# Output projection in passes of 4, 2, 1 and 1 tiles, with the seventh tile's norm, transposes and router inside the last pass

### What does this kernel compute?

```python
# D_MODEL = 2048, 4 groups of 4 experts, top-1 group, top-2 experts in it
merged = sigmoid(gate_a) * y_a + sigmoid(gate_b) * y_b
x = x + merged @ w_out                       # the output projection
h = rms_norm(x, g_ffn)
grp_prob = softmax(t @ w_router_group)       # t: rows of h
exp_logits = einsum('td,gde->tge', t, w_router_expert)
# top-1 group, top-2 experts in it, weights from both softmaxes
hid = silu(einsum('td,edf->tef', t, w_gate_e)) * einsum('td,edf->tef', t, w_up_e)
x = x + einsum('tef,efd->td', hid * combine, w_down_e)
```

### What was edited?

The third pass (tiles 6 and 7) becomes two passes of one tile each, so the column groups are gone through once more, and five more of them are loaded. The work for tiles 0 to 5 is spread over the 24 matmul groups of the second and third pass and no longer over 31. Tile 6 is normed after the first matmul group of the last pass, its transposes stand behind the third to sixth, and its router behind the eighth; it uses the buffers that tile 5 used. Tile 7 alone follows. GpSimd's first loads of expert weights wait for tile 6's router too.

```diff
--- before.py
+++ after.py
@@ -537,7 +537,7 @@
     bank_free = {}
     adds = {}
     slot_of = {}
-    wo_seq = list(range(8)) + [0, 1, 2, 3, 4] + [5, 6, 7, 0, 1]
+    wo_seq = list(range(8)) + [0, 1, 2, 3, 4] + [5, 6, 7, 0, 1] + [2, 3, 4, 5, 6]
 
     def put(kind, **f):
         f["kind"] = kind
@@ -557,12 +557,12 @@
         assert adds[t][1] == 8
         same = t > 0 and buf == (0 if t <= 4 else 1) and t != 4
         square_free = {4: [("h2_turn", 16), ("h2_bf", 4)], 6: [("router_mm", 4)]}.get(t, [])
-        h2f_free = [("h2_turn", 4 * t), ("h2_bf", t)] if same else [("wo_mm", 64)] if t >= 6 else []
+        h2f_free = [("h2_turn", 4 * t), ("h2_bf", t)] if same else [("wo_mm", 64)] if t == 7 else []
         put("h2_norm", t=t, buf=buf, adds=adds[t][0], square_free=square_free, h2f_free=h2f_free)
 
     def turn(t, q4, buf, bank):
-        same = t in (1, 2, 3, 5)
-        h2T_free = [("router_mm", t)] if same else [("wo_mm", 64)] if t >= 6 else []
+        same = t in (1, 2, 3, 5, 6)
+        h2T_free = [("router_mm", t)] if same else [("wo_mm", 64)] if t == 7 else []
         put("h2_turn", t=t, q4=q4, buf=buf, bank=bank, free=free(bank), h2T_free=h2T_free)
         bank_free[bank] = ("h2T_act" if q4 % 2 == 0 else "h2T_dve", 2 * t + q4 // 2 + 1)
 
@@ -592,10 +592,10 @@
     side.append(lambda: router_back(5, 7))
     nside = len(side)
     slot_no = 0
-    for pas, (t_lo, t_hi) in enumerate(((0, 4), (4, 6), (6, 8))):
+    for pas, (t_lo, t_hi) in enumerate(((0, 4), (4, 6), (6, 7), (7, 8))):
         nb = 8 if pas == 0 else 4
         for ci in range(8):
-            cg = (ci + (0, 5, 2)[pas]) % 8
+            cg = (ci + (0, 5, 2, 7)[pas]) % 8
             slot = slot_of[cg]
             for t in range(t_lo, t_hi):
                 no = n["mm"]
@@ -606,24 +606,26 @@
                 adds[t] = (no + 1, adds.get(t, (0, 0))[1] + 1)
                 if pas >= 1:
                     slot_no += 1
-                    while side and nside - len(side) < slot_no * nside / 31.0:
+                    while side and nside - len(side) < slot_no * nside / 24.0:
                         side.pop(0)()
+            if pas == 3 and ci == 0:
+                norm(6, 1)
+            if pas == 3 and 2 <= ci < 6:
+                turn(6, ci - 2, 1, 4 + ci % 2)
+            if pas == 3 and ci == 7:
+                router(6, 1, 6)
             if ci < 5:
                 load_wo(slot)
             if pas == 0 and ci < 4:
                 put("load_x1", t=4 + ci)
     while side:
         side.pop(0)()
-    norm(6, 2)
-    norm(7, 3)
+    norm(7, 2)
+    router_back(6, 7)
     for q4 in range(4):
-        turn(6, q4, 2, q4)
-    for q4 in range(4):
-        turn(7, q4, 3, q4)
-    router(6, 2, 4)
-    router(7, 3, 5)
-    router_back(6, 6)
-    router_back(7, 7)
+        turn(7, q4, 2, q4)
+    router(7, 2, 5)
+    router_back(7, 4)
     return plan
 
 
@@ -1851,8 +1853,8 @@
             convert(e, what, j)
         w.wait_ge(sem["wo_mm"], 64)
         w.wait_ge(sem["merged"], 32)
-        w.wait_ge(sem["router_mm"], 6)
-        w.wait_ge(sem["h2_bf"], 6)
+        w.wait_ge(sem["router_mm"], 7)
+        w.wait_ge(sem["h2_bf"], 7)
         for i in range(9):
             if i == 7:
                 w.wait_ge(sem["h2_scaled"], 8)
```

### Where does the old version spend its time?

The page is one execution under the profiler, slowest core; times in us unless marked ns, Lnnn a source line. Parts: engine busy times, 40 slices in busy tenths (PEclk is TensorE's granted clock), DMA queues, the critical chain, the costliest instruction groups (busy, mean ns, idle before and its releaser), DMA issues.

```text
span 1794.1 us, 29712 instructions; the slowest of 8 cores (1776.1 to 1794.1 us)
## 1 busy us (share of the span) xinstructions
PE 1576.2 (88%) x11198; PEld 1030.3 (57%) x11198; DVE 773.7 (43%) x1211; ACT 678.4 (38%) x1148; POOL 143.3 (8%) x282
## 2 busy tenths in 40 slices
PE   2787888999999899899999999999579898998995
PEld 2453445656656665544444446888466666666762
DVE  4654444343433333221211222244417665765775
ACT  4665565655565465811111110133212332223221
POOL 0010202002002100011111100001010010010100
PEclk9897898999999999999999999999889999999998
DMA  9559996998998999647777735334489799697995
GB/s 247 207 81 114 118 118 97 115 113 114 114 116 107 116 114 123 165 112 127 129 137 129 118 71 167 121 118 120 82 179 243 182 214 251 158 226 195 224 253 215
DMA packets 56353, 266.96 MB, mean 149 GB/s; under 512 B 9360, under 2 KB 9616, under 8 KB 48080
## 3 DMA queue, kind: packets, MB, share of 16 engines
q0 software_dynamic: 27168, 152.06, 59.2%
q1 hardware_dynamic: 29040, 112.92, 18.8%
HBM read 408.61 MB, written 73.40 MB: 269 GB/s over the span
## 4 chain that ended last, share of the span: by engine, by line
PE 72%; DVE 10%; DMA 6%; issue 6%; ACT 4%; DVEq 0%; ACTq 0%; another core or an unknown queue 0%; SPq 0%
PE psum L983 13%; PE psum L1110 12%; PE psum L1214 7%; PE psum L1130 6%; PE psum L1116 6%; PE psum L995 6%; PE psum L1227 5%; DMA arena<-wbf 5%; DVE arena L1762 3%; PE psum L1090 3%; PE psum L1063 2%; PE psum L1179 2%; DVE arena L1722 2%; PE psum L1150 2%; ACT arena L1316 1%
## 5 line engine op out<-in xcount | busy, mean ns | idle before, releaser
L983 PE MATMUL psum<-arena 128*128 128x512 bf16 x1072 | 275.4, 396 | 4.3 <-DMA arena<-win 2.2
L1214 PE MATMUL psum<-arena 128*128 128x224 bf16 x2048 | 219.9, 261 | 14.7 <-DMA arena<-wbf 10.4
L1110 PE MATMUL psum<-arena 128*128 128x512 bf16 x1024 | 226.2, 379 | 0.0
L1214 PEld LDWEIGHTS psum<-arena 128*128 128x128 bf16 x2048 | 197.8, 99 | 46.9 <-issue 19.3
L1356 ACT ACTIVATE arena<-psum 128x512 bf16<-128x512 f32 x320 | 174.1, 572 | 77.4 <-PE psum L1063 63.6
L1110 PEld LDWEIGHTS psum<-arena 128*128 128x128 bf16 x1024 | 100.2, 98 | 120.6
L983 PEld LDWEIGHTS psum<-arena 128*128 128x128 bf16 x1072 | 104.4, 101 | 113.1 <-issue 29.1
L1516 DVE SCALAR_TENSOR_TENSOR arena<-psum,arena 64x512 bf16<-64x512 f32 (+1 forms) x121 | 90.6, 749 | 148.5 <-ACT arena L1325 147.6
L1762 DVE TENSOR_TENSOR arena<-psum,arena 128x1024 f32<-128x1024 f32 x128 | 149.8, 1220 | 6.4 <-PE psum L1239 5.0
L1227 PE MATMUL psum<-arena 128*128 128x512 bf16 x512 | 124.2, 394 | 18.7 <-DVE arena L1744 7.1
L1440 ACT ACTIVATE arena<-psum,arena 64x512 bf16<-64x512 f32 x128 | 87.3, 682 | 124.2 <-PE psum L1227 123.4
(11 more groups left out here) (166 smaller groups left out, 1807.5 us busy)
## 6 DMA issues: line engine op xcount, KB each, us to landing
wbf<-wexp POOLq DMA_DIRECT2D x108, 512.0 KB, 47.2
arena<-wbf SPq DMA_DIRECT2D x108, 512.0 KB, 12.6
arena<-wexp POOLq DMA_DIRECT2D x84, 512.0 KB, 10.5
arena<-win POOLq DMA_DIRECT2D x58, 512.0 KB, 10.8
arena<-xs SPq DMA_DIRECT2D x24, 1024.0 KB, 11.3
arena<-wobf SPq DMA_DIRECT2D x18, 1024.0 KB, 5.9
wobf<-wo POOLq DMA_DIRECT2D x8, 1024.0 KB, 64.3
arena<-wup POOLq DMA_DIRECT2D x16, 512.0 KB, 12.1
```

The source lines that it names most:

```text
L983: r = e.matmul(PS(s["bank"], 0, s["width"]), lhsT=wslot[slot][:, k, :], rhs=rhs, start=(k == 0), stop=(k == 15))
L1110: r = e.matmul(PS(bank), lhsT=wt[:, k, :], rhs=hTo[:, k, tl:tl + 512], start=(k == 0), stop=(k == 15))
L1214: r = e.matmul(PS(bank, f * 256, f * 256 + 4 * CAP), lhsT=Wv[:, k, :], rhs=X[:, k, e4 * 4 * CAP:(e4 + 1) * 4 * CAP], start=(k == 0), stop= ...
```

### How fast was the old version?

| what | before |
|---|---|
| median of the executions | 1798.14 us |
| the profiled execution | 1795.76 us |
| span of its slowest core (core 1) | 1794.1 us |
| spans of all cores | 1776.1 to 1794.1 us |
| TensorE busy | 1576.2 us (88%) |
| VectorE busy | 773.7 us (43%) |
| ScalarE busy | 678.4 us (38%) |
| output projection's matmuls (L1130), 1024 | 1094.7 us to 1245.9 us of the span |
| TensorE busy from 1153 to 1246 us | 90.28 of 93 us, granted clock 0.98 |
| TensorE busy from 1246 to 1264 us | 12.84 of 18 us, granted clock 0.91 |
| share of the 16 DMA engines busy, 1153 to 1246 us | 0.32 |

### Did it help?

New time over old: 1.0032, so close to no change.

The kernel before took 1797.8 us and the changed one 1803.92 us (medians of 20 executions each). The ratio of the undisturbed executions is 1.0032, with a 95% interval of 1.0019 to 1.0045, so the change costs 3.4 to 8.1 us.

A forecast was written before the change was run, and what follows sets the result against it. TensorE was taken to bound the projection while loads keep up. Terms -3.2 + 1.8 + 0.7 + 2.7 + 0.6 gave +2.6 us, about 2 us after overlap: 1800.2 us, range 1796.0 to 1804.8.

The forecast's parts named there:

- tile 6's transposes ahead of the last matmul: Last pass: tile 6's four steps of transposes, before largely hidden under tile 7's norm, delay the last matmul by 1.8 us.
- wait for tile 6's norm in the last pass: Last pass: transposes come three groups (5.25 us) after tile 6 ended, but its rows need some 5.9 us: 0.7 us.
- wait for loads in the last pass: Last pass: loads must land within about two groups, 3.5 to 4.4 us, but take 5.9 us: about 2.7 us of waiting.
- third pass, denser second pass: Projection before the last pass: the third pass, padded by routers, and the denser second add 0.6 us.
- shorter tail: From last projection matmul to last logits: 17.6 us becomes 14.4 us, 3.2 us less.
- The tail's mechanism: After the last matmul: only tile 7's norm remains, about 6 us, with tile 6's router fitting under that wait.
- the forecast's pieces: Tail: tile 7's norm about 6 us, 16 transposes 2.5, last copy 0.9, router 3.7, way back 1.2; stated as 14.4 us.
- the walk through the last pass's five loads: Last pass: following its five w_out loads, each landing in 5.9 us with three buffers, gives about 2.7 us of waiting.
- The last hop: From last logits to kernel end: everything behind waits for the logits, so their shift carries one for one to the end.
- The forecast's own upper branch: Last pass: late loads (12.7 us) or pauses lowering TensorE's clock cost 7 us more, 1807 us; slower by over 0.2%: 35%.

### Why the time lay in the predicted range, and which term was too small

The change makes the kernel 0.32% slower (0.19 to 0.45%), 1803.92 us against 1797.8 us. The main cause: the last pass works on one tile, so TensorE needs a new 1 MB column group of `w_out` every 2.2 us and gets one every 3.2 us (on core 4 five loads in 15.8 us, at 330 GB/s with the DMA engines 0.93 busy). Leaving those five loads out brought the last projection matmul 5.9 us forward and the time back to that of before (ratio 0.9993, 0.9974 to 1.0011). A fourth buffer, with the computation whole, brought it 4.3 us forward and the time back as well (0.9996, 0.9977 to 1.0015).

The prediction was 1800.2 us, with a range of 1796.0 to 1804.8 us that held the time. It gave a difference within 0.2% a chance of 58%, and slower by over 0.2% one of 35%; the second came true, though the interval of the measured 0.32% just reaches the 0.2%. The direction and the kinds of cost were foreseen, but the change itself, +2 us, was a third of the measured one, and it is the width of the range that held the time. The table sets the sum that was written down, term by term, against the means over 8 cores; the tail is the time from the last projection matmul to the last logits.

| term | forecast | measured | from |
|---|---|---|---|
| tile 6's transposes ahead of the last matmul | +1.8 | +1.8 | four times 0.44 us |
| wait for tile 6's norm in the last pass | +0.7 | +0.5 | the 0.46 us pause |
| wait for loads in the last pass | +2.7 | +5.9 | last matmul with the five loads less without them; about 0.7 of it is a lower clock |
| third pass, denser second pass | +0.6 | +0.7 | what is left of the last matmul's delay without those loads |
| shorter tail | -3.2 | -2.7 | 18.2 to 15.5 us |
| sum | +2.6 | +6.2 | |

- **The tail's mechanism held.** Tile 7's norm is now the only one behind the last matmul, and tile 6's router lies under it. On the two cores whose TensorE kept its clock the tail is 14.1 us, where 14.4 was forecast; on the others it is 15.6 to 17.0 us. That close a hit has some luck in it: the forecast's pieces (6, 2.5, 0.9, 3.7 and 1.2 us) add up to 14.3, and half of the 5.35 us for 32 transposes is 2.7 us and not 2.5; measured, 16 transposes took 1.94 us at full clock and 3.4 to 3.5 us on five cores where the clock was low.
- **The step that failed is the walk through the last pass's five loads.** It said that a load "lands in 5.9 us" and let each do so by itself. The 5.9 us was the median on core 1 of a kernel whose loads came one or two at a time: in the last 27 us of its projection, the DMA engines were 0.33 busy on core 4. In the new pass three buffers are released 1.75 us apart, and three loads share the engines. They landed after 6.4, 7.3 and 8.9 us on core 4. The rate sets the pass there: about 3.6 us until the first bytes move, 15.8 us for five loads, 0.5 us, and the last group's 1.8 us are 21.7 us, as the trace has it. With half the bytes per load, the stretch from the first projection matmul to the last logits fell from 175.4 to 170.3 us. The Trainium skill ("DMA: Bandwidth & Descriptors", section "Bandwidth") puts the share of each core at about 358 GB/s when both cores of a memory domain stream; this case's mean of 330 GB/s lies below that, but 5 us of the same stretch (1242.4 to 1247.4 us, core 4) ran at 398 GB/s, above it. Whether the other core of its domain was streaming then, and what bounds the rate, no run here shows.
- **The interleave earned less than it seems.** With the passes split and five more loads, but tile 6's norm, transposes and router left behind the last matmul, the stretch was 176.5 us, and with the interleave 175.4 us. Its four steps of transposes inside the last pass are nearly free there (0.6 us for 1.8 us of work), since they lie where TensorE would wait for a load anyway.
- **The last hop held too.** The prediction carried the shift of the logits one for one to the end. In the change and in all five experiments the time moved as the stretch up to the logits did, within the intervals of about 2 to 5 us to either side; nothing shows that the experts' stage hid or enlarged it.
- **The forecast's own upper branch was the right place to look.** It gave 7 us more if loads landed late or if the pauses lowered the clock. Both happened, in part: they landed late on every core, and on three of eight the clock of the last pass fell to 0.80 to 0.93. On the worst of them the pass took 26.2 us, and 21.0 to 23.4 us on the five that kept a clock of 1.00. With the five loads left out the pass took 16.5 us on every core, at a clock of 1.00, so the low clock came with the late loads. The weight of "slower" was too low because the rate of the loads was never put beside the pass's need: 1 MB in 2.2 us is 480 GB/s.

Had the last pass's loads kept up in full, the sum would be +0.3 us (1.8 + 0.5 + 0.7 - 2.7). In the kernel before, tile 6's transposes lay under tile 7's norm, and what the change takes from the tail it puts in front of the last matmul. Even without late loads there was little to gain.

### What carries over to other kernels?

Fewer tiles per pass over the same weights raises the rate at which weights are used. Before splitting a pass, divide the bytes of a load by the TensorE time that one load feeds, and put that beside the rate with several loads in flight, not beside one load's landing time. Look at more than one core before saying that pauses left the clock alone: here it held on five cores and fell on three. And before moving work from a tail into the stage ahead of it, look at what of it already lies under another wait in the tail: only the rest can be won.

### What did the runs show of the hardware?

The same tail, with the same idle times of TensorE in it (0.64, 2.04 and 0.94 us), took 14.1 us on some cores and 17.0 us on others of the same execution. Windows view of the changed kernel on core 7 and then on core 5, while each transposes tile 7 and starts its router (granted clock third from last):

```profile
1252.00:1254.00 2.00, 1.92 (x12) 1.52 (x10) 0.69 (x1) 1.43 (x3) 1.79 (x4) 0.61 1.03 201
...
1256.00:1258.00 2.00, 2.00 (x11) 1.68 (x10) 0.00 (x0) 0.00 (x0) 0.00 (x0) 0.50 1.07 215
```

```profile
1252.00:1254.00 2.00, 0.94 (x9) 0.97 (x10) 0.91 (x2) 0.16 (x1) 2.00 (x5) 1.00 0.92 141
...
1256.00:1258.00 2.00, 2.00 (x19) 2.00 (x20) 0.00 (x0) 1.05 (x1) 0.00 (x0) 1.00 1.04 207
```

On core 7 the clock fell towards 0.50 (1.2 GHz) within the transposes, after the first two of those idle times, and the router took 5.80 us; on core 5 it stayed at 1.00 and the router took 3.65 us. In the last pass it was alike: after pauses of 0.46 and 2.09 us core 4 kept a clock of 1.00, and after 0.46 and 1.67 us core 2 ran at 0.54 from 1232 to 1234 us. The Trainium skill ("TensorE: Matmul & The Clock Gate", Part 1, The HAM clock gate) says that how many matmuls run slow differs from run to run of one kernel; here it differs between the cores of one execution, by up to 2.9 us in a tail of 14 to 17 us. What decides it on a given core, no run here shows.
